# Weight pieces multiplied in two passes, gate rows written straight into place, and an end by token tile: a two-block model on one Trainium2 core

## The chip, the cores and the metric

The kernel runs on 1 core of one Trainium2 chip. The metric is device time in microseconds of one execution; lower is better. All tensors are float32; the projections use the fp32r type on TensorE.

## What is computed

Two small models one behind the other, on 256 tokens of width 2048. The first has two layers: a recurrent unit and windowed attention, then latent and differential attention. The second, conditioned by a vector `c` and a context of 256 tokens, has a retention and Fourier layer and a gated convolution layer. The part of the reference that the change touches is this:

```python
def second_block(x, c, ctx, c_ctx, ada_w, ada_b, norm_w, ...):
    sc = jax.nn.silu(c)
    for i in range(DEPTH):
        shift_x, scale_x, gate_x = jnp.split((sc @ ada_w[i] + ada_b[i])[:, None, :], 3, axis=-1)
        hx = _modulate(x, norm_w[i], shift_x, scale_x)      # rmsnorm(x) * (1 + scale) + shift
        if i % 2 == 0:
            yx, yc = _even_layer(...)                       # retention, Fourier, @ w_out
        else:
            yx = _odd_layer(...)                            # bg * conv(cg * xt) * silu(g) @ w_out
        x = x + gate_x * yx                                 # gate_x: 2048 numbers, the same for all tokens
    return _rmsnorm(x, final_norm_w)                        # x * rsqrt(mean(x*x) + eps) * w
```

Every `@` of the model reads its weights once from HBM, half a gigabyte in all.

## The kernel before

**Stages.** The program is 13 stages in a row, each with units and pieces: lru (4 units of 8 pieces), kv (1x8), swa (4x8), out0 (4x8), cq (3x8), diff (4x16), mla (4x8), out1 (4x8), ret (8x16), four (8x8), out2 (4x16), conv (16x16), out3 (4x16): 832 pieces. A piece is up to 1152 columns of weights on 128 partitions, usually 512 KB. A unit is what is accumulated in one set of PSUM banks; the small work on it (attention, scan, convolution) is done as steps placed behind certain pieces of the next unit.

**A piece's way.** SyncE (SP) loads it into one of four slots of `w_raw` (L498). ScalarE (ACT) rounds it to fp32r into `w_hi` (L678) and counts `s_hi`. VectorE (DVE) subtracts, `w_lo = w_raw - w_hi` (L1203), and counts `s_lo`. TensorE (PE) waits for `s_lo` in `run` (L1989) and calls `project`, where every product is three matmuls, since activations too are held as a high and a low half (columns 0:T and T:2T of `act`, of `act2` or of `cn`). `features` (L1807 to L1809) has the weights stationary and 256 tokens moving; `tokens` and `tokens_of` (L1818 to L1820) have the activations stationary and up to 512 weight columns moving. The last matmul of a piece counts `s_used`, which frees the slot for ScalarE four pieces later; SyncE's next load into `w_raw` waits for `s_lo`. Each engine runs its own list in order.

**Condition vectors.** `sc @ ada_w` (2048 x 12288) is made beside this on VectorE: SyncE mixes 256 KB pieces of `ada_w` into its queue, a ring of four, and `ada_step` adds each into an accumulator of 512 columns (L1192), 16 per group. Each load into the ring waits for `s_au`, VectorE's use of the slot. `ada_sums` (L1977) sums the group over partitions on TensorE, four matmuls of one column, and `ada_column` (L1173) adds the bias into columns of `ada_x`. Groups 16 to 19, the first gate, are made in the first units of four; 20 to 23, the second gate, in those of conv.

**Gate rows.** The gate is needed as rows, the same on all partitions. At piece 9 of unit 0 of out2 and out3 VectorE makes 16 diagonal matrices from columns of `ada_x` (`gate_diags`, L1577); behind piece 11 TensorE multiplies them with ones (`gates_rows`, L2271); ScalarE's step behind piece 12 copies four banks to `gate_rows`. Then `out_of` on VectorE multiplies each 512 columns of the output by the gate (L1562), adds them to `x` (L1566) and, in out3, multiplies by the final gain (L1570).

**The end.** After out3's last piece: VectorE adds both token tiles, ScalarE sums the squares (L716), `norm_root(6)` and `root(6)` make the inverse root, ScalarE scales token tile 0 (L684) and VectorE tile 1 (L1797), each in two halves of 1024 columns, and SyncE stores four times 512 KB (L516).

```python
te.wait_ge(s_lo, pieces_before(stage, i) + p + 1)      # run, TensorE
project(stage, i, p).then_inc(s_used, 1)
...
def tokens_of(out, hi, lo, a, kt, t, start, stop):
    ah, al = a[:, kt, t * P:(t + 1) * P], a[:, kt, T + t * P:T + (t + 1) * P]
    mm(out, ah, hi, start=start, stop=False, skip_group_check=True)
    mm(out, ah, lo, start=False, stop=False, skip_group_check=True)
    return mm(out, al, hi, start=False, stop=stop, skip_group_check=True)
```

## Time and profile before

| | us |
|---|---|
| median of 3 runs | 2738.05 (2737.61 to 2743.14) |
| the profiled execution | 2746.39 |
| its span | 2744.7 |
| TensorE (PE) busy | 2651.8 |
| TensorE weight loads (PEld) busy | 2348.7 |
| VectorE (DVE) busy | 1735.1 |
| ScalarE (ACT) busy | 1269.2 |
| HBM traffic | 194 GB/s over the span |

Matmuls overlap in the pipeline, so the durations of single ones (about 0.39 us for 512 columns) are longer than the step from one to the next. "Idle before" is the time in which an engine did nothing ahead of an instruction; the name behind the arrow is what ended it. The profiled execution is 0.3% longer than the median of the others.

### The profile page before, as it was taken

To read this page: it belongs to the slowest core of one execution; us is meant where nothing else is said; L and a number is where in the kernel's file an instruction comes from. 1 tells how busy PE (TensorE), PEld (TensorE's weight loads), DVE (VectorE), ACT (ScalarE), POOL (GpSimd) and SP (SyncE) were. 2 spreads that over 40 slices of the span, in tenths; PEclk is the share of its full clock that TensorE was granted. 3 is DMA by queue.
4 is the path that set the end of the run, shared out by engine and by line. 5 is a ranking of instruction groups with operands and counts; after the bars stand their busy time and mean duration, and the time that the engine had idled before them with its cause. 6 is when DMAs were issued, how large, how long until landed. Compare 5 with 4: busy or idle time off the path is not lost.

```text
span 2744.7 us, 41539 instructions
## 1 busy us (share of the span) xinstructions
PE 2651.8 (97%) x15505; PEld 2348.7 (86%) x15505; DVE 1735.1 (63%) x2248; ACT 1269.2 (46%) x1712; POOL 18.4 (1%) x33
## 2 busy tenths in 40 slices
PE   7999999999989899999999999999999999999997
PEld 7999889998977799999998898878888888888886
DVE  5778978886786755545557545566775555555644
ACT  4666444555545454444443344444444434444443
POOL 1000000000000000000000000000000000000000
PEclk9999999999999899999999999999999999999999
DMA  6565866774665555555557645548885666666564
GB/s 193 159 207 170 281 187 198 223 224 122 209 231 194 170 170 181 187 161 188 174 196 257 209 145 177 191 139 274 273 270 181 188 190 191 186 190 191 181 196 138
DMA packets 450702, 534.51 MB, mean 195 GB/s; under 512 B 32955, under 2 KB 343750, under 8 KB 449670
## 3 DMA queue, kind: packets, MB, share of 16 engines
q1 hardware_dynamic: 447840, 522.29, 60.1%
q0 software_dynamic: 2064, 10.11, 1.2%
q8 instruction: 91, 1.49, 0.2%
q14 instruction: 45, 0.37, 0.0%
q10 hardware_dynamic: 662, 0.25, 0.0%
HBM read 530.46 MB, written 2.10 MB: 194 GB/s over the span
## 4 chain that ended last, share of the span: by engine, by line
PE 85%; DVE 6%; DMA 3%; ACT 3%; DVEq 1%; issue 1%; SPq 1%; ACTq 0%
PE banks L1818 19%; PE banks L1819 19%; PE banks L1820 19%; PE banks L1807 7%; PE banks L1809 7%; PE banks L1808 7%; DVE w_lo L1203 2%; DMA w_raw<-in_ev_w_in 2%; PE banks L2207 1%; ACT w_hi L678 1%; PE banks L1977 1%; DVEq L1194 1%; DVE acc_x L1192 1%; PE banks L2262 1%; PE banks L2187 1%
## 5 line engine op out<-in xcount | busy, mean ns | idle before, releaser
L1203 DVE TENSOR_TENSOR w_lo<-w_raw,w_hi 128x1024 fp32r<-128x1024 f32 (+2 forms) x848 | 975.8, 1160 | 696.6 <-ACT w_hi L678 671.8
L678 ACT ACTIVATE w_hi<-w_raw 128x1024 fp32r<-128x1024 f32 (+2 forms) x848 | 844.2, 1006 | 991.0 <-PE banks L1820 743.5
L1818 PE MATMUL banks<-w_hi,act_hl 128*128 128x512 f32 (+3 forms) x2400 | 912.0, 380 | 8.7 <-DVE w_lo L1203 4.2
L1819 PE MATMUL banks<-w_lo,act_hl 128*128 128x512 f32 (+3 forms) x2400 | 908.8, 379 | 0.0
L1820 PE MATMUL banks<-w_hi,act_hl 128*128 128x512 f32 (+3 forms) x2400 | 908.2, 378 | 0.0
L1807 PE MATMUL banks<-act_hl,w_hi 128*128 128x256 f32 x2000 | 586.5, 293 | 32.4 <-DVE w_lo L1203 19.5
L1808 PE MATMUL banks<-act_hl,w_hi 128*128 128x256 f32 x2000 | 568.6, 284 | 0.0
L1809 PE MATMUL banks<-act_hl,w_lo 128*128 128x256 f32 x2000 | 568.6, 284 | 0.0
L1818 PEld LDWEIGHTS banks<-w_hi,act_hl 128*128 128x128 f32 x2400 | 452.5, 189 | 93.8 <-DVE w_lo L1203 6.6
L1820 PEld LDWEIGHTS banks<-w_hi,act_hl 128*128 128x128 f32 x2400 | 452.2, 188 | 81.2
L1819 PEld LDWEIGHTS banks<-w_lo,act_hl 128*128 128x128 f32 x2400 | 452.7, 189 | 79.6
L1807 PEld LDWEIGHTS banks<-act_hl,w_hi 128*128 128x128 f32 x2000 | 385.5, 193 | 46.5 <-DVE w_lo L1203 22.9
L1808 PEld LDWEIGHTS banks<-act_hl,w_hi 128*128 128x128 f32 x2000 | 385.8, 193 | 1.9 <-issue 0.7
L1809 PEld LDWEIGHTS banks<-act_hl,w_lo 128*128 128x128 f32 x2000 | 385.6, 193 | 0.0
L684 ACT ACTIVATE scr_b<-banks 128x512 f32<-128x512 f32 (+2 forms) x114 | 59.5, 526 | 82.2 <-PE banks L2271 21.2
L1192 DVE SCALAR_TENSOR_TENSOR acc_x<-const_b,silu_c,acc_x 128x512 f32<-128x512 f32 x120 | 89.7, 748 | 4.8 <-DMA const_b<-in_ada_w 0.5
L1192 DVE SCALAR_TENSOR_TENSOR acc_x<-y_mix,silu_c,acc_x 128x512 f32<-128x512 f32 x120 | 89.5, 746 | 1.7
L1192 DVE SCALAR_TENSOR_TENSOR acc_c<-ada_ring,silu_c,acc_c 128x512 f32<-128x512 f32 x120 | 89.5, 746 | 0.6
L1192 DVE SCALAR_TENSOR_TENSOR acc_x<-ada_ring,silu_c,acc_x 128x512 f32<-128x512 f32 x120 | 89.5, 745 | 0.0
L684 ACT ACTIVATE scr_a<-banks 128x512 f32<-128x512 f32 (+2 forms) x68 | 42.4, 662 | 68.1 <-PE banks L2076 30.6
L802 ACT ACTIVATE scr_a<-scr_a,soft 128x128 f32<-128x128 f32 x80 | 35.3, 442 | 27.0 <-DVE soft L1368 27.0
L937 ACT ACTIVATE scr_b<-banks 128x256 f32<-128x256 f32 x16 | 6.0, 382 | 78.5 <-PE banks L2207 78.5
(275 smaller groups left out, 1667.8 us busy)
## 6 DMA issues: line engine op xcount, KB each, us to landing
w_raw<-in_od_w_in SPq DMA_DIRECT2D x256, 512.0 KB, 4.0
w_raw<-in_ev_w_in SPq DMA_DIRECT2D x256, 256.0 KB, 3.7
w_raw<-in_l_w_in SPq DMA_DIRECT2D x96, 512.0 KB, 4.2
w_raw<-in_l_w_in SPq DMA_DIRECT2D x128, 256.0 KB, 3.2
ada_ring<-in_ada_w SPq DMA_DIRECT2D x128, 256.0 KB, 4.4
w_raw<-in_l_w_out SPq DMA_DIRECT2D x64, 512.0 KB, 5.0
y_mix<-in_ada_w SPq DMA_DIRECT2D x128, 256.0 KB, 3.2
const_b<-in_ada_w SPq DMA_DIRECT2D x128, 256.0 KB, 4.6
```

The lines of the kernel that those rows point to most:

```text
L678: last = nc.scalar.activation(dst(w_hi[:, p % RING, :]), src(w_raw[:, p % RING, :]), ACT.Copy)
L684: return nc.scalar.activation(dst, src, ACT.Copy, **k)
L802: last = nc.scalar.activation(v[:, h, lo:hi], v[:, h, lo:hi], ACT.Exp, bias=soft[:, 1, 2 * h + b:2 * h + b + 1], accum_out=soft[:, 2, 2 * ...
L1192: last = stt(acc, w, cond, acc, ALU.mult, ALU.add)
L1194: drain()
L1203: last = tt(dst(w_lo[:, p % RING, :]), src(w_raw[:, p % RING, :]), dst(w_hi[:, p % RING, :]).bitcast(F32), ALU.subtract)
L1807: mm(out, hi, a[:, kt, 0:T], start=start, stop=False, skip_group_check=True)
L1808: mm(out, hi, a[:, kt, T:2 * T], start=False, stop=False, skip_group_check=True)
L1809: return mm(out, lo, a[:, kt, 0:T], start=False, stop=stop, skip_group_check=True)
L1818: mm(out, ah, hi, start=start, stop=False, skip_group_check=True)
L1819: mm(out, ah, lo, start=False, stop=False, skip_group_check=True)
L1820: return mm(out, al, hi, start=False, stop=stop, skip_group_check=True)
```

## The change

1. **Two passes.** `features`, `tokens` and `tokens_of` take `which`. `project` waits for `s_hi`, issues the two matmuls of each product that read only `w_hi`, waits for `s_lo`, and issues the third. The last piece of a unit, and the first where a stage has more than two banks, are done in one pass as before; mla always has two. Within a product the order is now (high, high), (low activations, high weights), (high activations, low weights).
2. **Gate rows direct.** For the eight gate groups `ada_sums` multiplies ones (128x128) with the accumulator (512 columns), and `ada_column` adds the bias into `gate_rows`. The bias row is loaded there first, broadcast to 128 partitions, by two new loads on GpSimd's queue. `gate_diags`, `gates_rows`, `gate_rows_copy` and their waits are gone.
3. **End by token tile.** VectorE's last multiply and add are done for one token tile and then the other; ScalarE uses the square root once on a dummy ahead of the sums of squares, which loads its table; scale and store go in three parts, 0:512, 512:1024 and 1024:2048.

```diff
+        STORES = ((0, 512), (512, 1024), (1024, D))
...
             if stage == "four" and 2 <= first < 6:
-                return i - 2 + ADA_FOUR, 4 * (i - 2) + 32, 7, acc_x2, None, 1, 2
+                return i - 2 + ADA_FOUR, None, 7, acc_x2, None, 1, 2, i - 2
             if stage == "conv" and 2 <= first < 6:
-                return i - 2 + ADA_CONV, 4 * (i - 2) + 80, 7, acc_x2, None, 0, 2
+                return i - 2 + ADA_CONV, None, 7, acc_x2, None, 0, 2, i - 2
...
+                pool.wait_ge(S["ret"]["y"], COUNT["ret"] + 1)
+                pool.dma_start(gate_rows, d["ada_b_2"][0, 2 * D:3 * D].partition_broadcast(P)).then_inc(s_gbias, 16)
...
+                pool.wait_ge(s_n["lo"], NORM_BANKS[5] + 8)
+                pool.dma_start(gate_rows, d["ada_b_2"][1, 2 * D:3 * D].partition_broadcast(P)).then_inc(s_gbias, 16)
...
-                    12: [lambda: gate_rows_copy(1)]}))
...
-                sums3()
+                n = COUNT["out3"] - 1
+                nc.scalar.drain()
+                nc.scalar.activation(soft[:, 0, 0:1], ones[:, 0:1], ACT.Sqrt)
+                for t in range(TT):
+                    sc.wait_ge(s_added, COUNT["out2"] + n + t + 1)
+                    last = nc.scalar.activation(junk[:, 512 * t:512 * t + 512], x[:, t, ds(out_cols(n), 512)], ACT.Square,
+                                                accum_out=parts[:, t, n:n + 1])
+                last.then_inc(s_n["sum"], 1)
                 norm_root(6)
                 sc.wait_ge(s_inv, 1)
-                for h in range(2):
-                    half = slice(h * D // 2, (h + 1) * D // 2)
-                    copy(x[:, 0, half], gained[:, 0, half], scale=stat[:, 3, 0:1]).then_inc(s_first, 1)
+                for first, end in STORES:
+                    copy(x[:, 0, first:end], gained[:, 0, first:end], scale=stat[:, 3, 0:1]).then_inc(s_first, 1)
...
                 ve.wait_ge(s_aps, n + 1)
+                if row is not None:
+                    ve.wait_ge(s_gbias, 16 if stage == "four" else 32)
+                    rows = gate_rows[:, ds(row * ADA_N, ADA_N)]
+                    tt(rows, PS[:, bank, :], rows, ALU.add).then_inc(s_acol, 1)
+                    return
...
-                    9: [lambda: gate_diags(1, 32)]}))
...
-                add3(2, COUNT["out3"] - 1)
+                n = COUNT["out3"] - 1
+                part = slice(D - 512 * (n + 1), D - 512 * n)
+                for t in range(TT):
+                    full(ve, "out3", n, t + 1)
+                    tt(out_t[:, t, :], bank(PAIRS["out3"][n % 2][t]), gate_rows[:, part], ALU.mult).then_inc(s_free, 1)
+                    drain()
+                    tt(x[:, t, part], x[:, t, part], out_t[:, t, :], ALU.add).then_inc(s_added, 1)
...
             def project(stage, i, p):
+                piece = pieces_before(stage, i) + p
+                if stage != "mla" and (p == PIECES[stage] - 1 or p == 0 and len(BANKS[stage]) > 2):
+                    te.wait_ge(s_lo, piece + 1)
+                    return products(stage, i, p, ALL)
+                te.wait_ge(s_hi, piece + 1)
+                products(stage, i, p, HIGHS)
+                te.wait_ge(s_lo, piece + 1)
+                return products(stage, i, p, LOWS)
+
+            def products(stage, i, p, which):
...
+                if row is not None:
+                    mm(PS[:, bank, :], ones[:, :], x_sum[:, :], start=True, stop=True, skip_group_check=True)\
+                        .then_inc(s_aps, 1)
+                    return
...
                         if group and p == group[5]:
                             ada_sums(group)
-                        te.wait_ge(s_lo, pieces_before(stage, i) + p + 1)
                         project(stage, i, p).then_inc(s_used, 1)
...
-            def gates_rows(n):
-
-                te.wait_ge(s_acol, ADA_CONV if n == 1 else ADA_END)
-                for q in range(16):
-                    te.wait_ge(s_gd, 16 * (n - 1) + q + 1)
-                    r = mm(PS[:, 4 + q // 4, (q % 4) * P:(q % 4 + 1) * P], ones[:, :],
-                           gate_diag[:, q, :], start=True, stop=True, skip_group_check=True)
-                r.then_inc(s_gb, 1)
```

How the change moves instructions, at two places. First TensorE in unit 4 of four, the end of piece 1 and the small work behind it, before (`piece_lo` and `piece_hi` are the counters of `w_lo` and `w_hi`, `four_y` and `four_folded` those of the unit's small steps):

```order
L1807 MATMUL banks<-act_hl,w_hi 128x256
L1808 MATMUL banks<-act_hl,w_hi 128x256
L1809 MATMUL banks<-act_hl,w_lo 128x256
L1807 MATMUL banks<-act_hl,w_hi 128x256
L1808 MATMUL banks<-act_hl,w_hi 128x256
L1809 MATMUL banks<-act_hl,w_lo 128x256
L2228 MATMUL banks<-const_b,scr_b 128x256 [waits four_y,four_folded]
L2228 MATMUL banks<-const_b,scr_b 128x256 x3
L2231 MATMUL banks<-const_b,scr_b 1x256 x2
L1807 MATMUL banks<-act_hl,w_hi 128x256 [waits piece_lo]
```

The same place with the change:

```order
L1818 MATMUL banks<-act_hl,w_hi 128x256
L1819 MATMUL banks<-act_hl,w_hi 128x256
L1818 MATMUL banks<-act_hl,w_hi 128x256
L1819 MATMUL banks<-act_hl,w_hi 128x256
L1821 MATMUL banks<-act_hl,w_lo 128x256 [waits piece_lo]
L1821 MATMUL banks<-act_hl,w_lo 128x256 x7
L2259 MATMUL banks<-const_b,scr_b 128x256 [waits four_y,four_folded]
L2259 MATMUL banks<-const_b,scr_b 128x256 x3
L2262 MATMUL banks<-const_b,scr_b 1x256 x2
L1818 MATMUL banks<-act_hl,w_hi 128x256 [waits piece_hi]
```

The eight matmuls with `w_lo` moved from their products to the end of the piece, and with them the wait for it; the piece now begins with a wait for `w_hi`. The number of matmuls is the same.

Second TensorE in unit 0 of out2, between pieces 11 and 12, before (`mix_lo` counts the low halves of the activations):

```order
L1818 MATMUL banks<-w_hi,act_hl 128x512
L1819 MATMUL banks<-w_lo,act_hl 128x512
L1820 MATMUL banks<-w_hi,act_hl 128x512
L2271 MATMUL banks<-scr_b,ones 128x128 [waits gate_diags_ready,ada_cols_read]
L2271 MATMUL banks<-scr_b,ones 128x128 [waits gate_diags_ready] x15
L1818 MATMUL banks<-w_hi,act_hl 128x512 [waits piece_lo,mix_lo]
```

And with the change:

```order
L1836 MATMUL banks<-w_lo,act_hl 128x512 [waits piece_lo]
L1836 MATMUL banks<-w_lo,act_hl 128x512 x3
L1833 MATMUL banks<-w_hi,act_hl 128x512 [waits piece_hi,mix_lo]
L1834 MATMUL banks<-w_hi,act_hl 128x512
L1833 MATMUL banks<-w_hi,act_hl 128x512
L1834 MATMUL banks<-w_hi,act_hl 128x512
```

The 16 gate matmuls between the pieces are gone, and piece 12 follows the low pass of piece 11. (One float32 matmul, as in L2271, is two instructions in the trace; an fp32r one is one.)

## Rows read from the trace of the kernel before

**Rows 1.** The page, part 1: busy time and share of the span by engine.

```profile
PE 2651.8 (97%) x15505; PEld 2348.7 (86%) x15505; DVE 1735.1 (63%) x2248; ACT 1269.2 (46%) x1712; POOL 18.4 (1%) x33
```

**Rows 2.** Who waited for whom, weight loads: us in total, times, longest.

```profile
PEld banks L1807 <- DVE w_lo L1203: 25.4, 26, 4.9
...
PEld banks L1818 <- DVE w_lo L1203: 6.6, 5, 1.9
```

**Rows 3.** Timeline, TensorE at five waits: start, length, instruction, [idle before <- ended by].

```profile
77.43 0.39 PE L1807 MATMUL banks<-act_hl,w_hi 128*128 128x256 f32 x1 [1.16 <-DVE w_lo L1203]
...
471.30 0.39 PE L1807 MATMUL banks<-act_hl,w_hi 128*128 128x256 f32 x1 [2.24 <-DVE w_lo L1203]
...
684.76 0.58 PE L1807 MATMUL banks<-act_hl,w_hi 128*128 128x256 f32 x1 [4.74 <-DVE w_lo L1203]
...
820.97 0.50 PE L1818 MATMUL banks<-w_hi,act_hl 128*128 128x512 f32 x1 [1.32 <-DVE w_lo L1203]
...
1540.91 0.38 PE L1807 MATMUL banks<-act_hl,w_hi 128*128 128x256 f32 x1 [1.74 <-DVE w_lo L1203]
```

**Rows 4.** Timeline, VectorE and ScalarE ahead of the wait that ends at 684.76.

```profile
683.49 2.35 DVE L1203 TENSOR_TENSOR w_lo<-w_raw,w_hi 128x1024 fp32r<-128x1024 f32 x2
...
679.09 1.99 ACT L678 ACTIVATE w_hi<-w_raw 128x1024 fp32r<-128x1024 f32 x2
```

**Rows 5.** Windows: length, busy by engine (instructions), PEclk granted, DMA share, GB/s.

```profile
682.00:689.00 7.00, 4.24 (x20) 4.24 (x21) 4.77 (x7) 5.20 (x8) 0.00 (x0) 0.51 0.38 110
1540.90:1545.00 4.10, 4.09 (x24) 4.09 (x25) 3.43 (x4) 1.05 (x2) 0.00 (x0) 0.65 0.67 213
...
1397.00:1545.00 148.00, 139.87 (x1039) 131.29 (x1038) 101.87 (x129) 57.02 (x70) 2.86 (x4) 0.99 0.78 255
```

**Rows 6.** Timeline, TensorE in unit 0 of out3, gate rows and piece 13.

```profile
2581.01 3.73 PE L2271 MATMUL banks<-scr_b,ones 128*128 128x128 f32 x32
2588.91 0.50 PE L1818 MATMUL banks<-w_hi,act_hl 128*128 128x512 f32 x1 [1.44 <-DVE w_lo L1203]
```

**Rows 7.** Timeline of the end, all engines.

```profile
2730.69 1.23 DVE L1566 TENSOR_TENSOR x_res<-x_res,scr_b 128x1024 f32<-128x1024 f32 x1
...
2733.30 1.28 ACT L697 ACT_TABLE_LOAD   x1
...
2733.56 0.17 DVE L1221 TENSOR_SCALAR stat<-stat 128x2 f32<-128x2 f32 x1
2734.60 0.20 ACT L697 ACTIVATE stat<-stat 128x2 f32<-128x2 f32 x1
...
2736.06 2.19 ACT L684 ACTIVATE x_res<-y_mix,stat 128x1024 f32<-128x1024 f32 x2 [1.26 <-DVEq L1794]
...
2737.24 2.90 SPq L516 DMA_DIRECT2D out<-x_res  x4
```

**Rows 8.** The chain that ended last: start, length; eight float32 matmul instructions, 256 columns.

```profile
1604.22 1.73 PE banks L2228 x8
```

**Rows 9.** By line: the column add and the multiply from PSUM, ns min/median/max.

```profile
L1173 DVE TENSOR_TENSOR ada_x<-banks,param_cols x24: 152/161/163, 281.5 to 2057.5; 128x4 f32<-128x4 f32 x14, 128x4 f32 x10
...
L1562 DVE TENSOR_TENSOR scr_b<-banks,scr_b x16: 680/683/693, 1683.7 to 2729.9; 128x512 f32<-128x512 f32 x16
```

**Rows 10.** DMA issues: size, median us to landing; the first broadcast of a gain.

```profile
y_mix<-in_final_norm_gain POOLq DMA_DIRECT2D x1, 1024.0 KB, 13.2
```

**Rows 11.** Timeline, VectorE in out3: pieces with `act2`, then pieces with `act`.

```profile
2653.95 1.23 DVE L1203 TENSOR_TENSOR w_lo<-w_raw,w_hi 128x1024 fp32r<-128x1024 f32 x1 [1.57 <-ACT w_hi L678]
...
2656.75 1.23 DVE L1203 TENSOR_TENSOR w_lo<-w_raw,w_hi 128x1024 fp32r<-128x1024 f32 x1 [1.57 <-ACT w_hi L678]
...
2717.46 1.23 DVE L1203 TENSOR_TENSOR w_lo<-w_raw,w_hi 128x1024 fp32r<-128x1024 f32 x1 [1.49 <-ACT w_hi L678]
2720.18 1.23 DVE L1203 TENSOR_TENSOR w_lo<-w_raw,w_hi 128x1024 fp32r<-128x1024 f32 x1 [1.49 <-ACT w_hi L678]
```

**Rows 12.** DMA of the stores, 2738.0 to 2743.6: packets, bytes, mean rate.

```profile
DMA packets 575, 2.10 MB, mean 375 GB/s; under 512 B 63, under 2 KB 63, under 8 KB 574
```

More of the change, by code:

```diff
@@ L1132, in _ @@
                     5: [step(four, 6, n)],
-                    7: [y_ready("four"), *mixes("out2", 11)],
-                    12: [lambda: gate_rows_copy(1)]}))
+                    7: [y_ready("four"), *mixes("out2", 11)]}))
             if wanted("conv"):
@@ L1558, in add @@
                         return
-                    ve.wait_ge(s_gr, 1 if stage == "out2" else 2)
                     for t in range(TT):
@@ L1771, in _ @@
                     4: mixes("out2", 10),
-                    7: [step(four, 7, COUNT["four"] - 1), *mixes("out2", 11)],
-                    9: [lambda: gate_diags(1, 32)]}))
+                    7: [step(four, 7, COUNT["four"] - 1), *mixes("out2", 11)]}))
             if wanted("conv"):
@@ L1789, in _ @@
                     6: [step(conv, 8, COUNT["conv"] - 1)],
-                    8: mixes("out3", 11),
-                    9: [lambda: gate_diags(2, 80)]}))
-                add3(2, COUNT["out3"] - 1)
+                    8: mixes("out3", 11)}))
+                n = COUNT["out3"] - 1
[5 more added lines that the diff above has]
+                    tt(x[:, t, part], x[:, t, part], out_t[:, t, :], ALU.add).then_inc(s_added, 1)
+                ve.wait_ge(s_gain, 32)
+                drain()
+                tt(gained[:, :, part], x[:, :, part], gain_bc[:, part].unsqueeze(1).broadcast_to([P, TT, 512]), ALU.mult)
                 root(6)
                 drain().then_inc(s_inv, 1)
-                for h in range(2):
-                    half = slice(h * D // 2, (h + 1) * D // 2)
-                    ts(x[:, 1, half], gained[:, 1, half], stat[:, 3, 1:2], None, ALU.mult).then_inc(s_second, 1)
+                for first, end in STORES:
+                    ts(x[:, 1, first:end], gained[:, 1, first:end], stat[:, 3, 1:2], None, ALU.mult).then_inc(s_second, 1)
         @block.tensor
@@ L1862, in project @@
                             r = features(out, slot, t * n + q * P, act, 2 * p + t,
-                                         first and t == 0 and q % 2 == 0, last and t == 1)
+                                         first and t == 0 and q % 2 == 0, last and t == 1, which)
                         if last and q == 1:
@@ L1886, in project @@
                             r = tokens(bank(PAIRS[stage][i % 2][k]), slot, t * 512, 512, a, kt, k,
-                                       first and t == 0, last and t == 1)
+                                       first and t == 0, last and t == 1, which)
                         if last and k < TT - 1:
@@ L1925, in project @@
                             for k in range(TT):
-                                r = tokens_of(half(3, k), hi, lo, cn, kt, k, st and k == 0, sp_)
+                                r = tokens_of(half(3, k), hi, lo, cn, kt, k, st and k == 0, sp_, which)
                         return r
@@ L1937, in two @@
                     def two(b, c, n):
-                        if first:
+                        if fresh:
                             enter(stage, i, n)
                         for q in range(2):
-                            r = features(half(b, q), slot, c + q * P, act, p, first and q == 0, last)
+                            r = features(half(b, q), slot, c + q * P, act, p, first and q == 0, last, which)
                         return r
@@ L1946, in project @@
                     for k in range(TT):
-                        if first:
+                        if fresh:
                             enter(stage, i, 2 + k)
-                        r = tokens(bank((C, B)[k]), slot, 256, 512, act, p, k, first, last)
+                        r = tokens(bank((C, B)[k]), slot, 256, 512, act, p, k, first, last, which)
                         if last:
@@ L1952, in project @@
                     for k in range(TT):
-                        if first:
+                        if fresh:
                             enter(stage, i, 4 + k)
-                        r = tokens(PS[:, 3 + k, 0:384], slot, 128, 384, act2, p, k, first, last)
+                        r = tokens(PS[:, 3 + k, 0:384], slot, 128, 384, act2, p, k, first, last, which)
                         if last and k == 0:
@@ L1961, in project @@
                 for b in range(4):
-                    if first:
+                    if fresh:
                         enter(stage, i, 1 + b)
                     hi, lo = (w[:, 1 - b // 2, :, :] for w in blocks)
-                    r = tokens_of(bank(b), hi, lo, act, p, b % 2, first, last)
+                    r = tokens_of(bank(b), hi, lo, act, p, b % 2, first, last, which)
                     if last and b < 3:
@@ L2345, in _ @@
                 n = COUNT["conv"] - 1
-                stage_loop(te, "out3", run("out3"), none, placed({3: [step(conv, 3, n)], 11: [lambda: gates_rows(2)]}))
+                stage_loop(te, "out3", run("out3"), none, placed({3: [step(conv, 3, n)]}))
 _INS = ["x", "norm_gains", "final_norm_gain", "l0_w_in", "l0_conv_w", "l0_conv_b", "l0_gate_x_w", "l0_gate_x_b",
```

101 lines of the change are left out of this document (49 added, 52 removed).

## Prediction

> **What bounds the kernel now.** I read the page first. TensorE (PE) has a matmul in flight for 97% of the span [rows 1]; 3% of 2744.7 us, 93 us, is all that a change which leaves the projections' matmuls as they are can take from between them. So I asked the trace only two things: which waits make up those 93 us, and what the program does after its last matmul.
>
> The waits next. TensorE's weight loads waited 32.0 us in 31 places for the low half of a weight piece, `w_lo`, which VectorE (DVE) makes [rows 2]. The timeline shows the large ones: 1.16, 2.24, 4.74, 1.32 and 1.74 us [rows 3]. In the 4.74 us case ScalarE (ACT) is at the next two pieces' `w_hi` from 679.09, so this piece's own was ready when TensorE fell idle at 680.02, while `w_lo` is made only from 683.49 [rows 4]: the two matmuls of three that need only `w_hi` could have run. After two of the waits the granted clock is at its lower level, mean 0.51 and 0.65 [rows 5], so such an idle stretch costs twice.
>
> Then the two places of the gate rows, at piece 12 of unit 0 of out2 and of out3. The latter: 32 matmul instructions of 3.73 us, then 1.44 us of idle TensorE one piece later [rows 6], because ScalarE stands in its step 12 waiting for those matmuls and makes the next `w_hi` late. The out2 place has the same lines with the same lengths to 0.05 us.
>
> Last the end. After the last matmul a serial chain runs: add, square sums, mean, table load, square root, scale, store [rows 7].
>
> **The change, part by part.**
>
> *Gate rows direct.* Both places lose 3.73 us of matmuls and the 1.44 us that followed: 2 x 5.17 = **10.3 us**, all on TensorE's own path; VectorE's 16 diagonals and ScalarE's copy go too and hide nothing. In their place each of eight column groups (four in four, four in conv) gets one 128x512 float32 matmul instead of four of one column. Eight 256-column instructions, four such matmuls, take 1.73 us [rows 8], so 512 columns are about 0.87; four one-column matmuls are eight instructions at the gate matmuls' 0.11 us [rows 6], 0.9. That swap is free. On VectorE a 0.161 us add becomes a 128x512 add from PSUM, 0.683 us [rows 9]: 0.52 more, eight times. In conv it hides, since no wait of [rows 3] lies there. In four it doesn't: from 1397 to 1545 the DMA engines are busy at 0.78 [rows 5], and SyncE's in-order queue mixes weight loads with condition-weight loads that wait for VectorE's use of the ring. That loop (load, `w_hi`, `w_lo`, sums, next load) doesn't pass through TensorE, and the new add stands in it ahead of the unit's first sum. It counts for the units that still have sums behind it, three: **-1.6 us**. The two bias rows arrive by 1 MB broadcast loads on GpSimd's (POOL's) queue, ahead of the `fno` loads and ahead of the last gain. The nearest row, a 1 MB broadcast that ran with the context's 2 MB, took 13.2 us to land [rows 10], and the 1.32 us wait at 820.97 follows it. Bounds: 0, if it lands in the free time before unit 1's loads, and 3.7 us, 1 MB at the 255 GB/s of this stretch [rows 5] plus nothing hidden. I take **-0.5 us**; conv's load comes in a stretch without waits, 0. Nobody waits for the bias itself: it is issued a unit ahead of its first reader.
>
> *Pieces in two passes.* `project` waits for `w_hi`, runs the two thirds that need it, then waits for `w_lo`. A piece takes 2.72 to 2.80 us (the steps between `w_lo` rows in [rows 11]), so the first pass covers up to **1.9 us** of a wait, once: where VectorE stays behind, the next piece finds the same VectorE. So I don't count every wait.
> - 77.43: 1.16 us, a first piece of a two-bank stage: all, **1.2**.
> - 471.30: VectorE is behind over three pieces; 2.24 us and two small ones, of which **1.9**.
> - 684.76: 4.74, of which **1.9**. The clock was low from 682 to 689 with TensorE busy 4.24 of 7.00 us [rows 5], 2.1 us lost. With a pass in the middle of the idle stretch half of that, **1.0**. Later waits in mla go with the same head start; if VectorE's own steps come earlier, they gain again: **0.6**, between 0 and 2.
> - 820.97: 1.32, but the last piece of a unit still waits for everything, which gives half back: **0.7**.
> - four: the loop above sets the pace, and the head start counts once, at its end, 1540.91: **1.7**, and the low clock of 0.65 behind it (4.1 us x 0.35 is 1.4) about **1.2**.
> - Norm starts and unit 0 of lru: 0; there the activations' halves or the last piece, in one pass, decide.
>
> Together 10.2; with the two costs above, 8.1. Each piece has one more wait. Where it is met already it costs nothing, as the first matmul of a piece today: steady pieces follow each other at 2.72 us, twelve matmuls without a gap [rows 11].
>
> *The end.* The table load for the square root fills 2733.30 to 2734.58, while the mean is ready at 2733.73 [rows 7]: fetched ahead, it gives 0.85. By token tile, the last add covers 512 columns and not 1024 (1.23 us becomes about 0.65), and the multiply ahead of it starts some 0.15 later: 0.4. The first store waits for a scale of 512 columns and not 1024 (ScalarE 1.1 us, so 0.5 less), and the stores move 2.10 MB at 375 GB/s [rows 12] from their start to the end, so an earlier start is an earlier end. Half the bytes now go in rows of 2 KB: 0 to 0.6 us, I take 0.2. **1.5 us.**
>
> The Trainium skill, "ScalarE: Activation LUTs", What ACT_TABLE_LOAD costs, puts a switch of tables at 1283 ns and as much again for a drain. The trace shows the first (1.28 us) and not the second: the square root starts 0.02 us behind the load [rows 7]. By the page the end would gain some 1.4 us more and the sum would be 21.3. "DMA: Bandwidth & Descriptors", Bandwidth, has a rule against the three-part store, to batch DMAs to 1 MiB or more; by its 2.0 us fixed part for each of two more DMAs one after the other the end would be 4 us later and the sum 15.9. I keep to the row, in which four stores overlap.
>
> **Sum:** 10.3 + 8.1 + 1.5 = 19.9 us. The profiled execution took 2746.4 us, its span is 2744.7; the median of three runs is 2738.05, 0.3% below. Nothing in the sum scales with that, so it goes off the median: **2718.1 us**, 0.7% less. A measurement of this kernel can tell 0.2%, 5.5 us, from no change.
>
> **Rivals.**
> 1. *As summed*, 2718.1; own range 2711 to 2725. Chance 0.57.
> 2. *VectorE and ScalarE follow TensorE.* In diff, mla and four their steps wait for TensorE's scores and columns; if each head start brings the next `w_lo` forward, most waits go. 32.0 less 2.9 of the gates, 2.8 that exceeds a pass and some 6 in last pieces is 20; with 3.5 of clock, less 2.1, plus 11.8: 33.2 less, **2704.9**. For it: the mla waits recur in each unit. Against: in four the pace is the loop's. 0.14.
> 3. *The passes give nothing:* each head start is lost at the next piece where VectorE, a load or a last piece decides. 10.3 + 1.5 - 2.1: **2728.4**. For it: `w_lo` follows `w_hi` at once in many places, so `w_hi` is as late, and the split is then a change in name. 0.21.
> 4. *The new order of the matmuls runs at a lower rate.* Consecutive matmuls now change bank after one or two and read other addresses. The trace has two rates for the same twelve matmuls, 2.80 us where activations come from `act2` and 2.72 elsewhere [rows 11], so something in the addresses matters. There are 832 pieces: from 0.024 us each the gain is gone, from 0.031 the kernel is slower by over 0.2%. If half of them went from 2.72 to 2.80, +33 us: **2751**. Against: the two rates hold for all three kinds of matmul in a piece, whichever comes first, and for banks held for three or for six matmuls. 0.08, half of it within 0.2%.
>
> **Numbers.** The range runs from 2703, under case 2, to 2731, over case 3 with the broadcast's bound of 3.7. Case 1, case 2 and nearly all of case 3 are faster by over 0.2%: 0.90. Same: 0.02 of case 3 and half of case 4, 0.06. Slower: 0.04.
>
> **What would show it.** Right: no matmul between pieces 11 and 12 of out2 and out3 and no wait at 13; TensorE's wait for `w_lo` down from 32.0 to about 15 us; no low clock after the waits in mla and four; the square root starting within 0.1 us of the mean; six stores, the first of them 1.7 us nearer to the last matmul than now. Units of four that take 0.5 us longer than their 33 confirm the loop. Wrong: pieces of conv above 2.75 us in steady state (case 4); waits for `w_lo` or `w_hi` whose sum stays near 29 us (case 3); a `w_hi` wait of several us in four's unit 1, which would be the broadcast.

## The result

| | us |
|---|---|
| changed kernel, median of 6 runs | 2729.89 (2726.56 to 2732.19) |
| before, median of its 6 runs | 2739.56 (2737.61 to 2743.14) |
| ratio, 95% interval | 0.9962, 0.9949 to 0.9975 |
| its profiled execution and span | 2726.56, 2724.9 |

The change gives 9.7 us (7 to 14) where 19.9 were forecast. Two later measurements gave ratios of 0.9956 [0.9942, 0.9970] and 0.9950 [0.9936, 0.9963], so the middle of the three is 12 us. The two traces differ by 19.8 us, just the forecast; that is chance, as the second trace of the kernel before will show.

The profile of the changed kernel, part 1, to hold against [rows 1]:

```profile
PE 2639.1 (97%) x15393; PEld 2333.1 (86%) x15393; DVE 1733.2 (64%) x2218; ACT 1266.7 (46%) x1712; POOL 19.4 (1%) x35
```

Who waited for whom, weight loads (us in total, times, longest), to hold against [rows 2]:

```profile
PEld banks L1818 <- ACT w_hi L681: 3.2, 5, 1.4
PEld banks L1821 <- DVE w_lo L1211: 2.9, 4, 1.5
PEld banks L1818 <- DVE w_lo L1211: 2.7, 4, 0.9
PEld banks L1833 <- DVE w_lo L1211: 1.9, 2, 1.1
PEld banks L1833 <- ACT w_hi L681: 0.2, 1, 0.2
```

The waits of weight loads fell from 32.0 to 10.9 us, by more than was forecast. A weight load overlaps the matmuls ahead of it, so its wait is not all lost time. What TensorE's matmuls themselves stood idle for the weight halves is less. Before:

```profile
PE banks L1807 <- DVE w_lo L1203: 20.7, 21, 4.7
PE banks L1818 <- DVE w_lo L1203: 4.2, 3, 1.4
```

and changed:

```profile
PE banks L1818 <- DVE w_lo L1211: 4.8, 5, 2.9
PE banks L1821 <- DVE w_lo L1211: 2.0, 3, 1.3
PE banks L1818 <- ACT w_hi L681: 1.8, 2, 1.2
PE banks L1833 <- DVE w_lo L1211: 0.6, 1, 0.6
```

That is 24.9 us before and 9.2 with the change, 15.7 less, of which the gate rows take 2.9. The time did not follow. The end, timeline of all engines but TensorE, to hold against [rows 7]:

```profile
2713.07 0.63 ACT L1156 ACTIVATE y_mix<-x_res 128x512 f32<-128x512 f32 x1 [0.66 <-DVE x_res L1797]
2713.13 1.23 DVE L1800 TENSOR_TENSOR y_mix<-x_res,y_mix 128x1024 f32<-128x1024 f32 x1
...
2714.50 0.17 DVE L1229 TENSOR_SCALAR stat<-stat 128x2 f32<-128x2 f32 x1
2714.70 0.20 ACT L700 ACTIVATE stat<-stat 128x2 f32<-128x2 f32 x1 [0.91 <-DVE stat L1229]
...
2716.17 2.37 ACT L687 ACTIVATE x_res<-y_mix,stat 128x512 f32<-128x512 f32 x3 [1.26 <-DVEq L1802]
...
2716.92 3.12 SPq L515 DMA_DIRECT2D out<-x_res  x6
```

No table load stands between the mean and the square root, 0.03 us apart now.

The main tool from here on is one table, worked out from the traces: how long each unit takes, from the start of the last projection matmul of the unit before it to that of its own last. "Before2" is a second trace of the kernel before. "Gates" has the gate rows alone and "passes" the two passes alone. "Changed" has three traces. A head start is what the two passes are meant to give: matmuls that need only `w_hi` run while `w_lo` is still being made. "One order" is the changed kernel without the head start, "scratch" has a scratch of its own for mla's gate, and "fastest" and "fastest, one pass" come below. Of the stretches left out, cq 0 takes 34.7 to 36.2 and conv 0 56.5 to 57.9 us, by chance; the others are alike to 0.2.

```
us            before before2  gates passes  changed (3 traces)   one   scratch fastest fastest,
                                                                 order                 one pass
lru 0 (end)    51.02  50.75   50.84  52.74  52.45 51.26 51.00    50.95  52.13   49.49   51.15
lru 1 to 3     75.90  75.91   75.91  74.59  74.49 74.48 74.49    75.90  74.49   75.39   75.89
diff 0         55.07  55.07   55.07  53.15  53.13 53.15 53.13    55.07  53.15   53.13   55.06
diff 1         52.48  52.47   52.48  53.63  54.01 53.05 54.13    52.47  53.61   54.27   52.50
mla 0          35.42  32.32   33.90  33.86  32.33 33.88 32.36    32.36  35.44   32.35   35.46
mla 1          35.22  34.76   35.96  33.96  34.04 33.94 34.04    34.76  31.40   31.40   34.90
mla 2, 3       60.84  60.83   60.80  58.75  58.76 58.76 58.76    60.84  58.76   58.76   60.85
out1 0         35.30  35.28   36.29  37.48  37.72 36.74 37.60    35.24  37.74   36.10   33.08
out1 1 to 3    68.77  68.45   68.53  68.39  68.20 68.27 68.23    68.64  68.26   67.12   69.43
ret 0 to 7    494.92 494.93  494.94 496.89 496.89 496.91 496.89 496.82 496.90  496.46  496.46
four 0 to 5   194.05 194.59  195.05 190.31 191.52 194.74 192.45 192.05 192.09  192.12  191.43
out2 0         55.72  55.68   50.36  54.42  50.36 50.36 50.36    50.36  50.36   50.36   50.36
out3 0         50.38  50.37   45.05  49.10  45.05 45.05 45.05    45.05  45.04   45.05   45.05
end            15.24  15.25   14.72  15.26  13.78 13.78 13.76    13.74  13.78   13.76   13.84
```

### The profile page after: what moved, and what is told of

It is laid out like the page before. It is cut to its first block, busy times and chain, and to the rows that moved or that the text cites. A ratio compares the mean times of both kernels' runs of the same rounds, so it can differ in the third digit from the quotient of the medians.

```text
span 2724.9 us, 41285 instructions
## 1 busy us (share of the span) xinstructions
PE 2639.1 (97%) x15393; PEld 2333.1 (86%) x15393; DVE 1733.2 (64%) x2218; ACT 1266.7 (46%) x1712; POOL 19.4 (1%) x35
## 4 chain that ended last, share of the span: by engine, by line
PE 85%; DVE 5%; DMA 4%; ACT 2%; DVEq 1%; issue 1%; SPq 1%; ACTq 0%
PE banks L1833 19%; PE banks L1834 19%; PE banks L1836 19%; PE banks L1818 7%; PE banks L1821 7%; PE banks L1819 7%; DMA w_raw<-in_ev_w_in 2%; DVE w_lo L1211 2%; PE banks L2238 1%; DMA w_raw<-in_l_w_in 1%; ACT w_hi L681 1%; PE banks L2009 1%; DMA w_raw<-in_l_w_out 1%; DVEq L1202 1%; SPq L497 1%
## 5 line engine op out<-in xcount | busy, mean ns | idle before, releaser
L1836 PE MATMUL banks<-w_lo,act_hl 128*128 128x512 f32 (+3 forms) x2400 | 655.0, 378 | 0.0
L1818 PE MATMUL banks<-act_hl,w_hi 128*128 128x256 f32 x2000 | 526.3, 294 | 25.6 <-DVE act_hl L1270 8.5
L1836 PEld LDWEIGHTS banks<-w_lo,act_hl 128*128 128x128 f32 x2400 | 439.2, 188 | 81.9
L1819 PE MATMUL banks<-act_hl,w_hi 128*128 128x256 f32 x2000 | 508.3, 285 | 0.0
L1821 PE MATMUL banks<-act_hl,w_lo 128*128 128x256 f32 x2000 | 334.0, 284 | 2.1 <-DVE w_lo L1211 2.0
L1821 PEld LDWEIGHTS banks<-act_hl,w_lo 128*128 128x128 f32 x2000 | 288.4, 192 | 2.9 <-DVE w_lo L1211 2.9
L687 ACT ACTIVATE scr_b<-banks 128x512 f32<-128x512 f32 (+1 forms) x112 | 55.6, 501 | 57.2 <-PE banks L2218 16.4
```

What stands on the lines that cost most here:

```text
L687: return nc.scalar.activation(dst, src, ACT.Copy, **k)
L1818: mm(out, hi, a[:, kt, 0:T], start=start, stop=False, skip_group_check=True)
L1819: r = mm(out, hi, a[:, kt, T:2 * T], start=False, stop=False, skip_group_check=True)
L1821: r = mm(out, lo, a[:, kt, 0:T], start=False, stop=stop, skip_group_check=True)
L1836: r = mm(out, ah, lo, start=False, stop=stop, skip_group_check=True)
```

## The experiments

Ratios are to the kernel before in the same rounds; its medians there were 2741.65 (21 runs), 2742.45 (17), 2741.64 (15) and 2742.92 (9).

### Both kernels again, and each large part alone

The first two kernels are the two of this case, unchanged.

> The kernel before, unchanged, for a second trace of it and for the spread from execution to execution. The traced execution of before took 2746.4 us, above every other run of it (2737.6 to 2743.1); the traced one of the changed kernel took 2726.6, the least of its six (to 2732.2). So the two traces differ by 19.8 us and the medians by 9.7. Theory A (the first trace of before was an unusual execution): this trace takes 2737 to 2741, and against the first one the time is missing where VectorE or the DMA were behind: the 4.74 us wait in mla with its low clock (some 5 us with what follows), and parts of the waits in diff, out1 and four. Theory B (waits of before are the same in each execution, and it is the changed kernel that varies): this trace has all of them again, within 1 us in sum, and takes 2744 or more. Timed: ratio 1.000 within its interval, either way.

Ratio 1.0001 [0.9992, 1.0010], trace 2741.6 us, 4.8 less than the first one. Theory A fell in its main point: the 4.74 us wait is there again, to the hundredth. Of the missing 4.8 us 3.1 are in unit 0 of mla, and they are low clock. In unit 0 of mla the same 0.89 us wait precedes both, and the clock behind it is not the same. Windows, first trace:

```profile
660.00:670.00 10.00, 9.11 (x60) 8.91 (x59) 5.28 (x6) 2.22 (x4) 0.00 (x0) 0.75 0.53 145
670.00:680.00 10.00, 10.00 (x73) 9.26 (x72) 3.85 (x4) 5.91 (x8) 0.00 (x0) 0.91 0.23 65
```

and the second (columns as in [rows 5]):

```profile
660.00:670.00 10.00, 9.11 (x80) 8.90 (x79) 3.95 (x5) 3.58 (x6) 0.00 (x0) 1.00 0.44 125
```

Over all traces of this study that unit takes 32.3 to 33.2, 33.9 or 35.4 us, whichever kernel runs.

> The changed kernel, unchanged, for a second trace. Ratio again near 0.996 (-7 to -13 us). Theory A: 2728 to 2732, with 2 to 5 us more than in its first trace, lost in one or two of the stages mla, out1 and four. Theory B: over 2730, with a wait of 4 us or more in one place where the first trace has none. The steps that wait for no DMA are the same in both traces within 0.1 us: out2 and out3 5.3 us shorter than in before, ret 1.9 us longer, the end 1.4 shorter.

2729.47 us, trace 2728.4, as theory A has it. Its steps without DMA are those of the first trace to 0.1 us; diff, mla, out1 and four scatter by 1 to 3.

> The kernel before with the gate rows written straight into place and nothing else: one pass over each piece, the old order, the old end. Prediction's price: 10.3 less for the two places, 1.6 more in four and 0.5 more for the broadcast: -8.2 us, ratio 0.9970. The two traces shown have 5.36 and 5.33 us less in unit 0 of out2 and of out3. Theory A: -10.7 for these two, and little lost in four and out1: -9 to -11 us, ratio 0.9961 to 0.9967, so nearly all that the whole change gave. Theory B: the gate rows give 8 to 10 as well, and the passes have to be what is missing or lost.

Ratio 0.9963 [0.9950, 0.9977], 10 us less. Both places gain what they should, 5.36 and 5.33 us. From ret's end to the end of unit 5 of four it takes 195.05 us; four traces with neither adds nor passes have 189.2 to 194.6. Over all traces of the study the stretch takes 191.9 us on average without the row adds (5 traces) and 192.4 with them (12), so the cost of 2.1 us that I set there is not told from chance.

> The kernel before with each piece in two passes, and nothing else. Prediction's price: 10.2 us less, ratio 0.9963. Theory A: little is there to be saved in most executions, and the new order costs 1.9 us in ret (0.24 in each of eight units, as the two traces show): between -3 and +2 us, ratio 0.999 to 1.0007. Theory B: -7 to -10 us, ratio 0.9963 to 0.9975. In the trace of either: 1.4 us less in unit 2 of lru, ret 1.9 us longer, and no change in swa, out0, out2, out3 and conv over 0.2 us a unit.

Ratio 0.9982 [0.9973, 0.9991], 4.9 us less, between the theories; and 2.6 of them are the two waits at piece 13 of out2 and out3 (1.30 and 1.28 us in the table), which the gate rows remove anyway. Beside the gate rows some 2 to 3 us are left, by this subtraction.

### Where the head starts go

Ret in one pass:

```diff
-                if stage != "mla" and (p == PIECES[stage] - 1 ...
+                if stage == "ret" or stage != "mla" and (p == PIECES[stage] - 1 ...
```

> The changed kernel with the pieces of ret in one pass (the products still in the new order: low activations, then low weights). Units 1 to 7 of ret take 59.02 us in both traces of the changed kernel and 58.78 before, 2.0 to 2.3 us in the stage, and ret has no wait for w_lo that a pass could take away. Theory A (what costs is the regrouping into passes, which puts an instruction with other weights and another bank between): 58.78 us a unit again, stage 2.0 us shorter, timed 2 us below the changed kernel. Theory B (the order inside a product costs): 59.02 as in the changed kernel. No other unit changes but by chance.

Ratio 0.9948 [0.9935, 0.9962]. Units 1 to 7 of ret take 411.51 us as before, against 413.19 in the changed kernel, unit 0 83.45 against 83.70. So by the trace the grouping into passes costs 1.9 us there, the order inside a product nothing. (The timed runs cannot tell 2 us from nothing.)

Without the head start:

```diff
-                te.wait_ge(s_hi, piece + 1)
+                te.wait_ge(s_lo, piece + 1)
                 products(stage, i, p, HIGHS)
-                te.wait_ge(s_lo, piece + 1)
```

> The changed kernel with the wait for w_lo put ahead of the first pass: the same matmuls in the same order, but without the head start. Theory A (head starts are worth little beside the gate rows): timed +1 to +6 us against the changed kernel (ratio to before 0.996 to 0.998). In its trace: 1.4 us more in unit 2 of lru and 1.9 in unit 0 of diff, 0.7 in unit 1 of mla, 0.6 and 1.4 in units 2 and 3, of which out1's unit 0 gives 1.5 to 2.3 back, 0.6 in out2 and in out3 each at most (the gates' wait does not return, since the gate matmuls are gone), and ret unchanged at 59.02. Theory B (head starts are worth their 10.2 us): +8 to +12 us, ratio 0.999 to 1.001.

Ratio 0.9966 [0.9955, 0.9977], 2732.3 us; span 2726.5, where the changed kernel has 2724.9, 2726.7 and 2723.7. Its weight loads wait 30.8 us for `w_lo`, 20 more than those of the changed kernel for both halves. By the spans they cost 0 to 3, but this trace was the shortest of its seven runs, at a mean granted clock of 0.990 against 0.988 and 0.989; by the ratios (0.9966 against 0.9962, 0.9956 and 0.9950) they cost 1 to 4. Theory A holds. The column "one order" shows the exchange: head starts win 1.4 in lru, 1.9 in diff 0, 0.7 in mla 1 and 2.1 in mla 2 and 3; they lose 0.6 to 1.7 in diff 1, 1.5 to 2.5 in out1 0, and in lru 0 up to 1.5.

Three rows of the changed kernel's timeline name what TensorE meets instead of `w_lo`: at unit 1 of diff and of mla ScalarE's copy that frees the bank, in out1 VectorE's rotation.

```profile
486.82 0.36 PE L1818 MATMUL banks<-act_hl,w_hi 128*128 128x256 f32 x1 [1.31 <-ACT scr_a L687]
...
679.13 0.35 PE L1818 MATMUL banks<-act_hl,w_hi 128*128 128x256 f32 x1 [4.01 <-ACT scr_a L687]
...
776.34 1.66 PE L2195 MATMUL banks<-k_rope,scr_a 64*128 64x128 f32 x8 [4.25 <-DVE scr_a L1470]
```

In mla the copy at 678.39 waits for VectorE's last step of diff, since both use `at_g`; and `w_lo` stands behind the same step. The other engines in that stretch:

```profile
673.36 3.35 DVE L1456 RECIPROCAL scr_a<-scr_a 128x512 f32<-128x512 f32 x1 [0.70 <-ACT scr_a L888]
676.79 0.75 DVE L1458 SCALAR_TENSOR_TENSOR scr_a<-scr_a,sub_gain 128x512 f32<-128x512 f32 x1
677.62 0.69 DVE L1461 TENSOR_TENSOR y_mix<-scr_a 128x512 f32<-128x512 f32 x1
678.39 1.85 ACT L687 ACTIVATE scr_a<-banks 128x512 f32<-128x512 f32 x4 [2.22 <-DVEq L1742]
...
678.59 2.35 DVE L1211 TENSOR_TENSOR w_lo<-w_raw,w_hi 128x1024 fp32r<-128x1024 f32 x2
```

A scratch of its own for mla's gate takes the copy out of that chain:

```diff
+        mla_g = scr_a[:, 4352:4864]
-                    sc.wait_ge(s["y"], i + 1)
+                    if i > 0:
+                        sc.wait_ge(s["y"], i + 1)
                     full(sc, "mla", i, 5)
-                    copy(at_g, bank(C)).then_inc(s_free, 1)
+                    copy(mla_g, bank(C)).then_inc(s_free, 1)
+                    if i == 0:
+                        sc.wait_ge(s["y"], i + 1)
```

> The changed kernel with a scratch of its own for mla's gate, so that ScalarE's copy of the first bank in mla no longer waits for VectorE's last step of diff. In both traces of the changed kernel TensorE waits 4.01 us at the start of unit 1 of mla for that copy, after which the clock is low; the 4.74 us wait for w_lo of before lay over the same stretch. Theory A (the wait had two causes that end 0.7 us apart, both behind the same reciprocal of VectorE): TensorE starts the unit about 2.2 us earlier, waits for w_lo between the passes until the same moment as now, and unit 1 ends 1.0 to 1.3 us sooner, or 2.5 if the clock stays up. Theory B (the copy is late because of something else, ScalarE's own weight pieces): the wait stays at 3.5 us or more.

Ratio 0.9943 [0.9930, 0.9957]; unit 1 of mla 31.40 us, 2.64 less. Timeline of TensorE, the two waits that remain:

```profile
679.36 0.36 PE L1822 MATMUL banks<-act_hl,w_hi 128*128 128x256 f32 x1 [1.68 <-ACT scr_a L688]
...
682.42 1.22 PE L1825 MATMUL banks<-act_hl,w_lo 128*128 128x256 f32 x8 [0.91 <-DVE w_lo L1215]
```

The clock stays up from 679.3 to 683.5; in the changed kernel it was down behind the 4.01 us. Windows of the kernel with the scratch, then of the changed one:

```profile
679.30:683.50 4.20, 3.23 (x25) 3.06 (x26) 3.94 (x7) 2.49 (x5) 0.00 (x0) 1.00 0.06 4
```

```profile
679.00:683.50 4.50, 4.37 (x24) 4.40 (x25) 3.08 (x3) 4.42 (x7) 0.00 (x0) 0.62 0.51 125
48.00:52.50 4.50, 4.32 (x24) 4.35 (x25) 3.29 (x4) 3.70 (x7) 0.00 (x0) 0.62 0.53 159
```

The same scratch in the kernel before:

> The kernel before with mla's own scratch for the gate, and nothing else. Theory A (a wait with two causes, of which w_lo comes last in one pass): TensorE waits 4.74 us for w_lo at the start of unit 1 of mla, to 0.1 us as before, so the scratch alone gives 0, the passes alone 0.7, and both together 3.4. Theory B (the copy is the cause in both): 2 us less here too.

TensorE waits as before, for `w_lo`:

```profile
684.90 0.39 PE L1811 MATMUL banks<-act_hl,w_hi 128*128 128x256 f32 x1 [4.74 <-DVE w_lo L1207]
```

Unit 1 takes 34.90 us, between the two traces of before. (This kernel ran once, for its trace.) So scratch alone 0, passes alone 0.7 to 1.3, both 3.4 to 3.8: a wait with two causes, shown.

The last piece in two passes too:

```diff
-                if stage != "mla" and (p == PIECES[stage] - 1 or p == 0 and len(BANKS[stage]) > 2):
+                if stage != "mla" and p == 0 and len(BANKS[stage]) > 2:
-                    return r.then_inc(s_full, 1)
+                    return r.then_inc(s_full, 1) if which[1] else r
```

> The changed kernel with the last piece of every unit in two passes too. The last piece is where the waits of a unit now gather: 3.06 us at piece 7 of unit 0 of lru (and in two traces of three a low clock behind it), 0.8 at piece 7 of out1's unit 1, 0.4 to 1.0 at piece 7 of units 1 to 4 of four. Theory A (they are one head start away): lru unit 0 ends 1.9 to 3.3 us sooner, out1 0.8, four 1 to 2; against it the banks come full up to 1.9 us later and ScalarE's and VectorE's steps with them, which costs nothing where they have time. Timed -2 to -6 us against the changed kernel. Theory B (the head start only moves on to the next unit's first piece): the same time within 1.5 us in the trace, or longer.

Ratio 0.9995 [0.9986, 1.0004], 11 us worse than the changed kernel. Lru unit 0 ends at 49.48, as theory A said, though units 1 to 3 give 0.9 of it back; in conv theory B holds: each unit's banks come full so late that the next one's first piece waits for ScalarE's copy. Timeline of TensorE, unit 3:

```profile
2003.47 0.50 PE L1833 MATMUL banks<-w_hi,act_hl 128*128 128x512 f32 x1 [0.62 <-ACT scr_b L975]
```

Conv's units 1 to 15 take 683.76 us instead of 672.89.

The rotation step earlier:

```diff
-                    0: mixes("out1", 2),
-                    2: [step(mla, 2, n), step(mla, 3, n), step(mla, 4, n)],
+                    0: [*mixes("out1", 2), step(mla, 2, n)],
+                    2: [step(mla, 3, n), step(mla, 4, n)],
```

> The changed kernel with VectorE's rotation step placed behind piece 0 of out1. TensorE waits there 4.25 and 2.29 us in the two traces of the changed kernel, 3.42 and 3.31 before. Theory A (the place of that step in VectorE's list is what takes back the 1.4 to 2.1 us that the two passes save in units 2 and 3 of mla): the wait falls to 1 us or less, and unit 0 of out1 ends 2.5 to 3.5 us sooner. Theory B (the weight pieces of out1 come late): the wait moves to pieces 1 to 3, and the unit ends within 1 us of now.

In its one run, the traced one, the wait for the rotation is gone, and unit 0 of out1 takes 34.53 us, 2.2 to 3.2 less; 1.2 stay behind at its piece 6, and units 1 to 3 take 1.0 more. Between the theories.

The end alone:

> The kernel before with the new end alone. Prediction's price 1.5 us; the traces of the changed kernel take 13.8 us from the last matmul of the projections to the end, those of before 15.2. By trace 13.8 here too. Timed a ratio of 0.9995, not told from 1 by these rounds. A rival (the end gains only beside the gate rows written direct): 14.7 us, as in the kernel with the gate rows alone.

Ratio 0.9996 [0.9986, 1.0005]; from the last matmul to the end 13.82 us, as in the changed kernel. The old end takes 15.24, 15.25 and 15.26 us in three traces but 14.72 and 14.71 in two others (the gate rows alone, and the scratch in the kernel before), by chance. So the new end gives 0.9 to 1.5 us.

### What the passes are worth

The changed kernel without its passes, the changed kernel, and the fastest version in one pass were timed in the same rounds, the fastest itself in earlier ones (its kernel before 2741.64 us, theirs 2742.92). The fastest has all four edits above, the last piece in two passes only in lru and out1:

```diff
-                if stage != "mla" and (p == PIECES[stage] - 1 or p == 0 and len(BANKS[stage]) > 2):
+                one = stage not in ("lru", "out1") and p == PIECES[stage] - 1 or p == 0 and len(BANKS[stage]) > 2
+                if stage == "ret" or stage != "mla" and one:
```

> The changed kernel with four edits on top: ret in one pass, mla's own scratch for the gate, the last piece in two passes in lru and out1 alone, and VectorE's rotation step of mla's last unit placed behind piece 0 of out1 and not behind piece 2. Theory A (a head start is kept only where the next common wait is moved too): against the changed kernel 2.0 us less in ret, 2.6 in unit 1 of mla, 1 to 3 in lru, 0.9 in unit 1 of out1, 3 in unit 0 of out1: 2718 to 2721 timed, ratio to before 0.991 to 0.993. Theory B (the next wait takes it again): ret and mla alone, 2724 to 2727.

2719.68 us, ratio 0.9917 [0.9904, 0.9931], 22 us below the kernel before, 9 to 10 below the changed one, inside theory A's range. Of the 2.0 us of ret 1.5 are lost in its unit 0 (84.95 us, 83.4 before). They are low clock: piece 1 of that unit starts at the lower level here and at the full one in the changed kernel. Windows over that piece, fastest, then changed:

```profile
902.57:907.15 4.58, 4.58 (x20) 4.10 (x20) 4.04 (x7) 1.13 (x3) 0.00 (x0) 0.66 0.40 115
```

```profile
909.75:912.91 3.16, 3.16 (x19) 2.89 (x19) 2.75 (x5) 1.04 (x2) 0.00 (x0) 1.00 0.10 22
```

The fastest version in one pass has the same (84.98 us, clock 0.68), so it is no price of the passes; the kernel with the last pieces in two has it too (85.06 us), and no other trace. In unit 0 of out1 piece 6 ends 6.71 us behind piece 5 instead of 2.72, with the next wait ahead of it. Timeline of TensorE:

```profile
792.20 0.50 PE L1837 MATMUL banks<-w_hi,act_hl 128*128 128x512 f32 x1 [2.16 <-DVE act_hl L1318]
```

> The changed kernel without its two passes: gate rows direct and the new end, every piece in one pass in the old order. Sum of the single parts by trace: out2 and out3 10.7 us less, the end 1.4. Theory A (beside the gate rows the passes are worth 0 to 3 us: the waits for w_lo that they take away, about 20 us of them, come back at banks, small steps, last pieces and in ret): ratio to before 0.9955 to 0.9965, at most 3 us above the changed kernel in the same rounds. Theory B (the passes are worth their 10 us): 0.999 or more of the changed kernel plus 8, ratio 0.998 or above.

2731.35 us, ratio 0.9959 [0.9945, 0.9972], theory A. Its weight loads wait 27.8 us for `w_lo`. Its page, part 1:

```profile
PE 2642.5 (97%) x15393; PEld 2336.1 (86%) x15393; DVE 1734.0 (64%) x2218; ACT 1267.0 (46%) x1712; POOL 19.4 (1%) x35
```

> The changed kernel once more, in the same rounds as the kernel without the passes. Ratio to before 0.9956 to 0.9962 as in the two measurements so far. In the trace unit 0 of mla takes 32.3, 33.9 or 35.4 us, as in all the traces so far, by how long the clock is low behind the idle stretch at piece 5.

2728.15 us, ratio 0.9950. So beside the other two parts the passes give 3.2 us by the medians and 3.7 by the traces (spans 2727.4 and 2723.7). The five runs of each overlap (2727.43 to 2732.48 and 2725.31 to 2730.21), so these rounds alone do not tell 3.2 us from nothing or from 5. The traces say where it stands: outside its busy time TensorE has 84.9 us of the span without the passes (2727.4 less 2642.5) and 85.8, 86.1 and 86.4 with them. In sum the passes took no idle time away that these traces show; they moved it.

> The fastest version so far with every piece in one pass: gate rows direct, new end, mla's own scratch for the gate, VectorE's rotation step behind piece 0 of out1. The fastest version took 2719.7 us, ratio 0.9917. Theory A (a head start is kept where the next common wait has been moved): without the passes w_lo decides again, the scratch gives 0 in unit 1 of mla (34.8 us instead of 31.4), units 2 and 3 of mla take 60.8 instead of 58.8, unit 0 of diff 55.1 instead of 53.1, unit 2 of lru 1.4 more: 2724 to 2727, that is 4 to 7 us for the passes here against 0 to 3 in the changed kernel. Theory B (the scratch and the rotation step carry the gain, the passes nothing): 2719 to 2721.

2730.59 us, ratio 0.9956 [0.9942, 0.9969]: the scratch and the rotation step without passes give 0.8 us, the passes on top of them 10.9, or 9.6 when each is held against the kernel before of its own rounds. That is for passes placed better than in the changed kernel, with ret in one pass and the last pieces of lru and out1 in two. The traces have 10.5, of which 3.1 are unit 0 of mla and 1.4 cq 0, both chance. Without them it is 6, inside theory A's 4 to 7; 3.5 of that is unit 1 of mla.

## Why the prediction was wrong

The time lies inside the range only because the range reached over rival 3. The gain is about half of what was forecast, and one of its three parts, the two passes, accounts for most of what is missing.

**Gate rows: right.** 10.7 us in the traces for 10.3, and 10 timed with their costs. The waits at piece 13 went with them. That the passes would have taken 2.6 of them as well does not matter, since I counted them once.

**Costs in four: not seen.** 1.6 for the row adds and 0.5 for the broadcast lie inside a scatter of 189 to 195 us for that stretch. The broadcast's upper bound was also added up wrong: 1 MB at 255 GB/s is 4.1 us, not 3.7. Nothing else hangs on it but the top of the range. The forecast that its units take 0.5 us longer is not confirmed.

**The end: right in its first half, the stores under-priced.** The first store starts 5.81 us behind the start of the last matmul and not 7.76. The stores take 7.98 us, where the old ones took 7.48 in three traces and 6.95 in two: 0.5 to 1.0 where I took 0.2. So the part gives 0.9 to 1.5 us for 1.5. The Trainium skill has a rule in "DMA: Bandwidth & Descriptors", Bandwidth, to batch DMAs to 1 MiB or more, and on the same page, Anatomy of one DMA, a fixed part of 2.0 us for each. The estimate of 4 us that I worked out from the latter for two more DMAs is not borne out for stores that overlap. Neither is the estimate from the drain that the Trainium skill adds to a table load ("ScalarE: Activation LUTs", What ACT_TABLE_LOAD costs): fetching the table ahead gave the 0.85 us of the row (from the mean to the root 0.87 us before, 0.03 now), not 1.4 more.

**Pieces in two passes: this step failed.** 10.2 us forecast, 3.2 measured, and not told from nothing by those rounds alone. Its terms (gain in us; less than 0 is a loss):

| place | forecast | traces |
|---|---|---|
| lru unit 2 | 1.2 | 1.4 |
| lru unit 0 | 0 | 0 to -1.7 |
| diff | 1.9 | 1.9, then -0.6 to -1.7 in the next unit |
| mla unit 1, with clock | 2.9 | 0.7 to 1.3 |
| mla units 2 and 3 | 0.6 | 2.1, then -1.4 to -2.4 in out1 |
| out1 unit 1 | 0.7 | 0.1 to 0.6 |
| four | 2.9 | 0.3: 192.4 us on average without the head start (8 traces), 192.1 with it (9); single traces scatter by 5.9 |
| ret | 0 | -2.0 |

The waits that I had priced did go or shrink, so I had read their lengths right. What failed is the step from a wait's length to its worth, up to 1.9 us a head start. I had not asked when the next thing that TensorE needs would have been there: in mla the bank, which comes 0.73 us before `w_lo`, because both wait for one step of VectorE; in the unit behind diff 0 again the bank; in out1 VectorE's rotation. My words were that two matmuls of three could have run when TensorE fell idle; they could not, for they had no bank. The clock did not come back either: the wait is 4.01 instead of 4.74 us and the clock behind it is at 0.62. In lru unit 0 the three waits of before (0.56, 1.33, 0.92 us, the clock at 1.00 behind them) are one of 2.90 us ahead of the last piece, behind which five traces of seven show the low clock. With the last piece in two passes as well the unit ends at 49.48 us, so it is there that the time was lost. My rival 3, the passes give nothing, came nearest: it said 2728.4, measured were 2729.9. I gave it 0.21. Of its reasons the last pieces were right and a late `w_hi` was mostly not (TensorE idles 1.8 to 2.7 us for it); banks and small steps it did not have. Its sign was wrong too: I expected waits for weight halves near 29 us, and they are 10.9, since the lost time now stands under other names.

**The new order.** Rival 4 is true on a small scale and in one stage: 2.0 us in ret, nothing in conv, where a piece takes 2.72 us as before. I had it as a catastrophe of 33 us or nothing, and not as a term.

**The level.** The median of three that I started from, 2738.05, is 3.6 us below that of 21 later runs. Of the 11.8 us between forecast and result this is a third. I also read the waits' worth from a trace 4.8 us longer than the next one, 3.1 of it low clock in one unit.

Open: why the grouping costs time in ret and not in conv, and what shifts the clock in unit 0 of mla and of ret from one execution to the next.

## What to carry to other kernels

Before you price the removal of a wait, look for the second cause: what else must the waiting instruction have, and when did that come? Here weight loads waited 27.8 us under one name without the passes and 10.9 to 13.3 with them, the time fell by some 3, and TensorE's idle time in sum did not fall. In unit 1 of mla two edits that give 0 and about 1 us alone give 3.4 to 3.8 together, so try the head start and the next cause as a pair. And take the level and the clock from several runs and two traces: in one unit chance alone was 3.1 us.

## What was not expected of the hardware

Behind the same 0.89 us wait the granted clock was 1.00 in one execution and 0.75, then 0.91, in another of the same kernel; unit 0 of mla differs by up to 3.1 us by that, where 21 runs of that kernel spread over 8.6 us; unit 0 of ret differs by 1.5, and its piece 1 has 0.66 or 1.00. The same 18 matmuls of each piece of ret take 3.18 us in two passes and 3.16 in one. VectorE's reciprocal of 512 columns takes 3.35 us where a multiply takes 0.69.
